# Bringing the tokens of expert pairs 1 to 7 by an indirect transfer and turning them, in place of one-hot products

## The chip, the cores and the metric

The kernel runs on one core of one Trainium2 chip. The metric is the device time of one execution in microseconds (us), the median of several executions. All data are fp32. "PE" is TensorE's matmul side and "PEld" its weight load, "DVE" VectorE, "ACT" ScalarE, "POOL" GpSimd, "SP" SyncE. An fp32 matmul shows as two records in the trace, a transpose (a matmul against the identity) as one.

## What is computed

A backbone of four layers (Fourier mixing, neighbourhood attention, gMLP, Mamba-2 SSD) serves 128 context tokens and 128 latent tokens, 256 rows of 1024 channels. After each mixer comes a mixture of experts, and it is this part that the change is about:

```python
def hier_moe(h, w_gr, b_gr, w_er, b_er, w_gate, w_up, w_down):
    t = h.reshape(-1, D_MODEL)
    ...                                  # softmax over 4 groups, top 1; over its 4 experts, top 2
    combine = jnp.einsum('tk,tke->te', w, sel)          # weight of each token for each of 16 experts
    hg = jnp.einsum('td,edf->tef', t, w_gate)
    hu = jnp.einsum('td,edf->tef', t, w_up)
    act = jax.nn.silu(hg) * hu * combine[:, :, None]
    return jnp.einsum('tef,efd->td', act, w_down).reshape(h.shape)
```

Each token is taken by two of the 16 experts. An expert has three matrices of 1024x512 (gate, up, down), 2.1 MB each.

## The kernel before

Experts are worked in 8 pairs (x = 0 to 7), and each expert has room for 64 tokens (CAP), so a pair has 128 slots; a rare overflow has its own path (`spilled`), which these inputs don't take. `xn` (128 x 2 x 1024) holds the 256 token rows of the layer's MoE; `route` (L1497 on) gives `place`, the slot of each token in each expert, and `w16`, its weight.

For a pair, DVE makes two 256x128 one-hot matrices (`build_onehot`, L1537): `onehot` (token t is in slot j) and `onehot_w` (the same times the weight). PE's `gather(x)` (L977) forms the pair's tokens, channels on partitions, as products of `xn` with `onehot`: 8 blocks of channels x 2 blocks of tokens, 16 matmuls of 128x128 (L986) into PSUM banks 4 and 5, and then turns `onehot_w` with two transposes (L991) into bank 3. ACT's `gathered(x)` (L1342) copies the banks to `xg` (two copies, L1347) and `ghT` (L1349).

PE's order within a layer is written out in the loop at L1096. Iteration x is: gate product of pair x (`gate_product`), up product (`up_product`; both are `pair_rows`, L1004), down product of pair x-1 (L1039), four transposes of the activated values (`act_transposes`, L1024), `gather(x+1)`, and `scatter(x-1)` (L1055), which multiplies the down product by `ghT` and so puts the rows back on their tokens. DVE multiplies gate and up (`activated`, L1737), then scales and adds the scattered rows to `hid` (`add_rows`, L1746 and L1750), then builds the one-hots of pair x+2. After iteration 7 come the down product and scatter of pair 7.

The weights come from DRAM on SP's queue, one 2 MB load after the other in a fixed order (`LOADS`: G0 G0 U0 U0 G1 G1 U1 U1 D0 D0 G2 G2 U2 U2 D1 D1 ..., two experts each), into seven rooms of 2 MB: four of `ring`, two at the end of `arena`, and one made of halves of `gate` and `acc` (two transfers of 1 MB, L433). `load` (L390) first waits until the product that last read the room is done (`room_free`, L374; the wait and the transfer are on L393), so at most seven matrices are in the rooms or on their way. A product waits for both of its matrices (`arrive`). "D6.1" below is the down matrix of the second expert of pair 6.

POOL issues the few small transfers (gate rows, constants, states of layer 3, `final_g` at L561) and computes only in layer 3's mixer; in the MoE parts it has nothing to do.

Of the kernel before, what the change touches and what calls it, by code (L numbers as in the profile page):

```python
# [18 lines left out]
FP32 = mybir.dt.float32  # L19
# [137 lines left out]
def build(nc, a, o):  # L157

    ctx = ExitStack()
    with ctx:  # L160
# [34 lines left out]
        spilt = sb("spilt", [P, E + 1])  # L195
        ovi = ctx.enter_context(nc.sbuf_tensor("ovi", [P, 1], mybir.dt.int32))
# [14 lines left out]
        onehot = carve(2048, S, P)  # L211
        onehot_w = carve(2304, S, P)
# [109 lines left out]
        onehot_ready, gt_mm, gt_ev = sem("onehot_ready"), sem("gt_mm"), sem("gt_ev")  # L322
        xg_mm, xg_ev = sem("xg_mm"), sem("xg_ev")
# [134 lines left out]
        def _(pool):  # L458
# [97 lines left out]
            for e in range(2):  # L556
                pool.wait_ge(st_out[e], 32 * SG // 2)
            pool.wait_ge(seg_ready, 2 * S * SG)
            gate_spread(DEPTH - 1, 1)
# [14 lines left out]
        def _(pe):  # L574
# [113 lines left out]
            for n, l in enumerate(LAYERS):  # L688
# [288 lines left out]
                def gather(x):  # L977

                    G = PAIRS * n + x
                    pe.wait_ge(onehot_ready, G + 1)  # L980
                    for t in range(2):
                        pe.wait_ge(xg_ev, 2 * G)
                        for cc in range(4):
                            c = 4 * t + cc
                            for s in range(S):
                                last = nc.tensor.matmul(bank(4 + t, 4, P)[:, cc, :], xn[:, s, c * P:(c + 1) * P], onehot[:, s, :],  # L986
                                                        start=(s == 0), stop=(s == 1))
                        last.then_inc(xg_mm, 1)
                    pe.wait_ge(gt_ev, G)
                    for s in range(S):  # L990
                        last = nc.tensor.transpose(bank(3, S, P)[:, s, :], onehot_w[:, s, :], mat("ident"))  # L991
# [100 lines left out]
                gather(0)  # L1092
                if n < 3:
                    pe.wait_ge(mod_ready, 3 * (n + 1) + 1)
                for x in range(PAIRS):
                    gate_product(x)  # L1096
                    up_product(x)
                    if x:
                        down_product(x - 1)
                    else:  # L1100
                        gather(1)
                    act_transposes(x)
                    if 0 < x < LAST:
                        gather(x + 1)
                    if x:
                        scatter(x - 1)
                    if x == LAST:
# [13 lines left out]
        def _(act):  # L1121
# [57 lines left out]
            for n, l in enumerate(LAYERS):  # L1179
# [162 lines left out]
                def gathered(x):  # L1342
# [5 lines left out]
                    act.wait_ge(gt_mm, G + 1)  # L1348
                    A(ghT[:, x % 3, :], ps[3][:, 0:T], ACT.Copy).then_inc(gt_ev, 1)  # L1349
# [44 lines left out]
        def _(dve):  # L1394
# [13 lines left out]
            dve.wait_ge(pool_chain, EG)  # L1408

# [127 lines left out]
            def build_onehot(n, x):  # L1537

                G = PAIRS * n + x
                if G:  # L1540
                    dve.wait_ge(xg_mm, 2 * G)
                    dve.wait_ge(gt_mm, G)
# [4 lines left out]
                link(V.tensor_tensor(heads(onehot[:, :, :]), slots, of_pair(place), ALU.is_equal))  # L1547
# [325 lines left out]
```

## Time and profile before

| | |
|---|---|
| median of 3 runs | 1901.43 us (1901.33 to 1902.21) |
| the profiled execution, its own time | 1897.69 us |
| its span in the trace | 1895.9 us |
| PE busy | 1768.6 us, 93% |
| DVE, ACT, POOL busy | 28%, 19%, 5% |
| DRAM read / written | 608.34 MB / 4.33 MB |
| mean granted TensorE clock | 0.962 |

The profiled execution's own time is 1.8 us above its span, and 3.7 us below the median. The four MoE parts lie at about 138 to 371, 571 to 804, 1049 to 1282 and 1643 to 1876 us of the span. Busy tenths in the page are of 40 slices of 47 us. "DMA share" is the mean busy share of the core's 16 DMA engines; it can read slightly over 1 where packets overlap.

### The profile page before, as it was taken

The numbers are of one execution on the slowest core, as the hardware profiler recorded it, in microseconds if no ns is written. First come the engines' busy times: TensorE is split into PE (matmuls) and PEld (weight loads), VectorE is DVE, ScalarE is ACT, GpSimd is POOL, SyncE is SP. The second block draws the span as 40 slices with busy tenths as digits, with TensorE's granted clock in tenths as the row PEclk, the third lists the DMA queues.
The fourth block names the chain that finished last, engine by engine and source line by source line (L and its number), as shares of the span: only waits on it lengthen the run. The fifth ranks groups of instructions, "written<-read, shape, count | busy, mean of one in ns | idle before, by whom it ended". The sixth has DMA issues, their size and how long they took to land.

```text
span 1895.9 us, 20913 instructions
## 1 busy us (share of the span) xinstructions
PE 1768.6 (93%) x8794; PEld 939.6 (50%) x8794; DVE 526.8 (28%) x1149; ACT 361.9 (19%) x669; POOL 101.8 (5%) x171
## 2 busy tenths in 40 slices
PE   5999999899999999999889999999999979899995
PEld 2454344376554343366345444337785654544341
DVE  1131121310530221310032122224346871312123
ACT  2031111110421011121102111013224631211111
POOL 1000000000000000000000000000005730000000
PEclk9989999999899999999989999999999979799998
DMA  9999999997379999897436999989844735399991
GB/s 385 368 380 429 427 429 428 393 352 275 101 311 382 429 428 429 335 360 292 172 134 264 382 428 429 429 335 335 327 141 150 217 122 222 149 429 427 429 428 78
DMA packets 92850, 614.10 MB, mean 324 GB/s; under 512 B 7504, under 2 KB 7728, under 8 KB 51408
## 3 DMA queue, kind: packets, MB, share of 16 engines
q1 hardware_dynamic: 85584, 585.36, 76.1%
q0 software_dynamic: 7168, 27.33, 4.5%
q8 instruction: 74, 1.21, 0.3%
q14 instruction: 24, 0.20, 0.0%
HBM read 608.34 MB, written 4.33 MB: 323 GB/s over the span
## 4 chain that ended last, share of the span: by engine, by line
PE 86%; DVE 5%; DMA 3%; ACT 3%; issue 2%; POOL 0%; SPq 0%; DVEq 0%; ACTq 0%; POOLq 0%
PE psum L1004 23%; PE psum L589 15%; PE psum L582 12%; PE psum L1039 12%; PE psum L986 6%; PE psum L1055 6%; PE psum L632 4%; DMA ring<-in_ada_w 3%; PE psum L955 1%; PE psum L911 1%; PE psum L1024 1%; ACT arena L1347 1%; DVE arena L1682 1%; PE psum L673 1%; PE psum L655 1%
## 5 line engine op out<-in xcount | busy, mean ns | idle before, releaser
L1004 PE MATMUL psum<-ring,arena 128*64 128x512 f32 x1152 | 342.9, 594 | 0.0
L582 PE MATMUL psum<-at,ring 128*128 128x256 f32 x1024 | 224.4, 380 | 0.0
L582 PEld LDWEIGHTS psum<-at,ring 128*128 128x128 f32 x1024 | 193.5, 190 | 30.3 <-issue 2.9
L1004 PE MATMUL psum<-arena 128*64 128x512 f32 x608 | 190.0, 594 | 0.0
L1004 PEld LDWEIGHTS psum<-ring,arena 128*64 128x64 f32 x1152 | 107.9, 137 | 165.2 <-issue 165.2
L1746 DVE TENSOR_TENSOR outtmp<-psum,gate 128x512 f32<-128x512 f32 x128 | 87.7, 686 | 345.0 <-PE psum L1055 345.0
L1039 PE MATMUL psum<-ring,arena 128*64 128x512 f32 x624 | 183.1, 593 | 0.0
L589 PE MATMUL psum<-ring,at 128*128 128x512 f32 (+1 forms) x416 | 171.5, 569 | 0.4 <-DVE at L1600 0.4
L1055 PE MATMUL psum<-arena 128*128 128x512 f32 x256 | 117.6, 602 | 25.0 <-ACT arena L1347 14.3
L589 PE MATMUL psum<-ring,arena 128*128 128x512 f32 x288 | 127.3, 604 | 6.4 <-DVE arena L1622 5.7
L1737 DVE TENSOR_TENSOR arena<-arena,psum 128x512 f32<-128x512 f32 x32 | 34.0, 1064 | 356.7 <-PE psum L1004 356.7
L986 PE MATMUL psum<-arena,xn 128*128 128x128 f32 x1024 | 123.4, 280 | 3.7 <-issue 3.7
L986 PEld LDWEIGHTS psum<-arena,xn 128*128 128x128 f32 x1024 | 120.0, 196 | 7.2 <-issue 7.2
L589 PEld LDWEIGHTS psum<-ring,at 128*128 128x128 f32 x416 | 75.5, 190 | 85.7 <-issue 84.2
L1354 ACT ACTIVATE arena<-psum 128x1024 f32<-128x1024 f32 x32 | 32.7, 1023 | 411.6 <-PE psum L1039 411.6
L1039 PEld LDWEIGHTS psum<-ring,arena 128*64 128x64 f32 x624 | 58.1, 137 | 92.1 <-issue 92.1
L1004 PEld LDWEIGHTS psum<-arena 128*64 128x64 f32 x608 | 59.1, 137 | 87.0 <-issue 87.0
L632 PE MATMUL psum<-ring,condT 128*32 128x512 f32 x688 | 89.5, 654 | 11.0 <-DMA ring<-in_ada_w 10.4
L589 PEld LDWEIGHTS psum<-ring,arena 128*128 128x128 f32 x288 | 55.7, 194 | 76.5 <-issue 69.7
L1039 PE MATMUL psum<-arena 128*64 128x512 f32 x272 | 91.5, 592 | 0.0
L1750 DVE TENSOR_TENSOR hid<-hid,outtmp 128x512 f32<-128x512 f32 x128 | 88.6, 692 | 4.4
L1055 PEld LDWEIGHTS psum<-arena 128*128 128x128 f32 x256 | 46.0, 189 | 80.3 <-issue 66.7
(248 smaller groups left out, 1610.9 us busy)
## 6 DMA issues: line engine op xcount, KB each, us to landing
ring<-in_ada_w SPq DMA_DIRECT2D x43, 2048.0 KB, 10.0
ring<-in_moe_w_down SPq DMA_DIRECT2D x39, 2048.0 KB, 17.2
ring<-in_moe_w_up SPq DMA_DIRECT2D x38, 2048.0 KB, 13.9
ring<-in_moe_w_gate SPq DMA_DIRECT2D x34, 2048.0 KB, 15.7
arena<-in_moe_w_gate SPq DMA_DIRECT2D x22, 2048.0 KB, 12.3
arena<-in_moe_w_down SPq DMA_DIRECT2D x17, 2048.0 KB, 15.8
arena<-in_moe_w_up SPq DMA_DIRECT2D x16, 2048.0 KB, 14.5
ring<-in_ssd_w_in SPq DMA_DIRECT2D x12, 2048.0 KB, 9.9
```

What stands on the lines that cost most here:

```text
L582: last = nc.tensor.matmul(dst, slot(k)[:, c, m * P:(m + 1) * P], src[:, c, :], start=(c == 0), stop=(c == nk - 1))
L589: last = nc.tensor.matmul(dst, src[:, c0 + c, s * P:(s + 1) * P], slot(k)[:, wc0 + c, 0:cols], start=(start and c == 0), stop=(stop and c ...
L632: last = nc.tensor.matmul(ps[7][32 * g:32 * g + 32, :], condp[:, 2 * q + c, :], slot_rows(k)[:, c, g * SLOT_COLS:(g + 1) * SLOT_COLS], sta ...
L655: last = nc.tensor.matmul(turned[:, g0:g1, m, :], adarow[r0:r1, m * P:(m + 1) * P], chosen, start=True, stop=True)
L986: last = nc.tensor.matmul(bank(4 + t, 4, P)[:, cc, :], xn[:, s, c * P:(c + 1) * P], onehot[:, s, :], start=(s == 0), stop=(s == 1))
L1004: last = nc.tensor.matmul(ps[b][e * CAP:(e + 1) * CAP, :], rows, slot_half(k + e, 4, h)[:, c, :], start=(h == 0 and c == 0), stop=(h == 1 ...
L1039: last = nc.tensor.matmul(ps[6 + j][e * CAP:(e + 1) * CAP, :], actT[:, 2 * h + c, e * CAP:(e + 1) * CAP], slot_half(k + e, 2, h)[:, c, j * ...
L1055: nc.tensor.matmul(ps[row_bank(x, i)][:, :], ghT[:, x % 3, s * P:(s + 1) * P], ysb[:, x % 2, j * SLOT_COLS:(j + 1) * SLOT_COLS], start=Tru ...
L1354: A(ysb[:, x % 2, :].rearrange("p (j n) -> p j n", j=2), psum[:, 6:8, :], ACT.Copy).then_inc(y_ev, 1)
L1737: V.tensor_tensor(actv[:, 0, :].rearrange("p (c q) -> p q c", c=FF // P), turned(sgl[:, 0, :]), turned(ps[1]), ALU.mult)\
L1746: V.tensor_tensor(outtmp[:, j, :], ps[row_bank(x, i)][:, :], gate[:, 1, s, cols], ALU.mult).then_inc(out_scaled, 1)
L1750: last = V.tensor_tensor(hid[:, s, cols], hid[:, s, cols], outtmp[:, j, :], ALU.add)
```

## The change

For pairs 1 to 7 the product with the one-hot is replaced. After `xn` is complete, POOL writes it to a DRAM scratch (`xrows`, 1 MB, one for each layer). For each pair x from 1, POOL then fetches the 128 rows that the pair's slots name from `xrows` by an indirect transfer (0.5 MB) into `xn[:, x % 2, :]`, and PE turns them with 8 transposes (`turned_rows`). The row numbers come from PE and DVE: `prepare(x)` on PE turns `onehot_w` as before and adds two matmuls of `onehot` with a column of token numbers (`tokid`), DVE copies the result to `idx` as int32 (`prepared`) and also takes over the copy to `ghT` from ACT. Pair 0 keeps its product (`gather_first`). `onehot` and `onehot_w` get a second buffer, `prepare` and `prepared` move to other places in the loops: on PE `prepare(1)` stands behind `gate_product(0)`, `prepare(x+2)` at the end of iteration x. POOL's wait for the indirect transfer of pair x is for `idx` of x and for the reads of pair x-2's rows (pair 0's product for x = 1). The last gate spread of layer 3 and the load of `final_g` stand around these transfers on POOL's queue.

```diff
--- before.py
+++ after.py
@@ -193,6 +193,9 @@
         place = sb("place", [P, S, E])
         wspill = sb("wspill", [P, S, E])
         spilt = sb("spilt", [P, E + 1])
+        tokid = sb("tokid", [P, S])
+        idx = ctx.enter_context(nc.sbuf_tensor("idx", [P, PAIRS], mybir.dt.int32))
+        xrows = [nc.dram_tensor(f"xrows{i}", (T, D), FP32, kind="Internal").ap() for i in range(DEPTH)]
         ovi = ctx.enter_context(nc.sbuf_tensor("ovi", [P, 1], mybir.dt.int32))
         arena = sb("arena", [P, ARENA])
 
@@ -208,8 +211,8 @@
 
 
         xg = carve(0, 2, DC, P)
-        onehot = carve(2048, S, P)
-        onehot_w = carve(2304, S, P)
+        onehot = [carve(2048, S, P), carve(6912, S, P)]
+        onehot_w = [carve(2304, S, P), carve(7168, S, P)]
         ghT = carve(2560, 3, T)
         ysb = carve(3328, 2, D)
         sgl = carve(5376, 1, FF)
@@ -320,6 +323,7 @@
         tok_mm, tok_ev = sem("tok_mm"), sem("tok_ev")
         sel_ready, pos_mm, ov_known = sem("sel_ready"), sem("pos_mm"), sem("ov_known")
         onehot_ready, gt_mm, gt_ev = sem("onehot_ready"), sem("gt_mm"), sem("gt_ev")
+        xn_saved, idx_ready, rows_in = sem("xn_saved"), sem("idx_ready"), sem("gathered_rows_in")
         xg_mm, xg_ev = sem("xg_mm"), sem("xg_ev")
         sg_ready, act_ready, actT_mm, actT_ev = sem("sg_ready"), sem("act_ready"), sem("actT_mm"), sem("actT_ev")
         y_ev, out_mm = sem("y_ev"), sem("out_mm")
@@ -553,10 +557,19 @@
                         if u + 2 < S * SG:
                             pool.wait_ge(seg_ready, 2 * (u + 1))
                             spread_rows(u + 2)
-            for e in range(2):
-                pool.wait_ge(st_out[e], 32 * SG // 2)
-            pool.wait_ge(seg_ready, 2 * S * SG)
-            gate_spread(DEPTH - 1, 1)
+                if l == 3:
+                    for e in range(2):
+                        pool.wait_ge(st_out[e], 32 * SG // 2)
+                    pool.wait_ge(seg_ready, 2 * S * SG)
+                    gate_spread(n, 1)
+                pool.wait_ge(tok_ev, 4 * (n + 1))
+                pool.dma_start(xrows[n].rearrange("(s p) c -> p s c", p=P), xn[:, :, :]).then_inc(xn_saved, 16)
+                pool.wait_ge(xn_saved, 16 * (n + 1))
+                for x in range(1, PAIRS):
+                    pool.wait_ge(idx_ready, LAST * n + x)
+                    pool.wait_ge(xg_mm, 2 * (PAIRS * n + max(1, x - 1)))
+                    pool.indirect_dma_start(xn[:, x % 2, :], None, xrows[n], bass.IndirectOffsetOnAxis(idx[:, x:x + 1], 0))\
+                        .then_inc(rows_in, 16)
             pool.wait_ge(slot_done, AT[DEPTH - 1, f"U{LAST - 1}.1"] + 1)
             pool.dma_start(finalg[:, 0, :], a["final_g"].partition_broadcast(P)).then_inc(finalg_in, 16)
             for s in range(S):
@@ -974,21 +987,40 @@
                 if n < 3:
                     ada_turned(n + 1, 0)
 
-                def gather(x):
-
-                    G = PAIRS * n + x
+                def gather_first():
+
+                    G = PAIRS * n
                     pe.wait_ge(onehot_ready, G + 1)
                     for t in range(2):
                         pe.wait_ge(xg_ev, 2 * G)
                         for cc in range(4):
                             c = 4 * t + cc
                             for s in range(S):
-                                last = nc.tensor.matmul(bank(4 + t, 4, P)[:, cc, :], xn[:, s, c * P:(c + 1) * P], onehot[:, s, :],
+                                last = nc.tensor.matmul(bank(4 + t, 4, P)[:, cc, :], xn[:, s, c * P:(c + 1) * P], onehot[0][:, s, :],
                                                         start=(s == 0), stop=(s == 1))
                         last.then_inc(xg_mm, 1)
+
+                def turned_rows(x):
+
+                    G = PAIRS * n + x
+                    pe.wait_ge(rows_in, 16 * (LAST * n + x))
+                    pe.wait_ge(xg_ev, 2 * G)
+                    for t in range(2):
+                        for cc in range(4):
+                            c = 4 * t + cc
+                            last = nc.tensor.transpose(bank(4 + t, 4, P)[:, cc, :], xn[:, x % 2, c * P:(c + 1) * P], mat("ident"))
+                        last.then_inc(xg_mm, 1)
+
+                def prepare(x):
+
+                    G = PAIRS * n + x
+                    pe.wait_ge(onehot_ready, G + 1)
                     pe.wait_ge(gt_ev, G)
                     for s in range(S):
-                        last = nc.tensor.transpose(bank(3, S, P)[:, s, :], onehot_w[:, s, :], mat("ident"))
+                        last = nc.tensor.transpose(bank(3, S, P)[:, s, :], onehot_w[x % 2][:, s, :], mat("ident"))
+                    if x:
+                        for s in range(S):
+                            last = nc.tensor.matmul(ps[3][:, T:T + 1], onehot[x % 2][:, s, :], tokid[:, s:s + 1], start=(s == 0), stop=(s == 1))
                     last.then_inc(gt_mm, 1)
 
                 def pair_rows(x, w, b):
@@ -1089,21 +1121,26 @@
                     pe.wait_ge(v_added, 33 * n + 2 * E + 1)
 
                 pe.wait_ge(tok_ev, 4 * (n + 1))
-                gather(0)
+                gather_first()
+                prepare(0)
                 if n < 3:
                     pe.wait_ge(mod_ready, 3 * (n + 1) + 1)
                 for x in range(PAIRS):
                     gate_product(x)
+                    if x == 0:
+                        prepare(1)
                     up_product(x)
                     if x:
                         down_product(x - 1)
                     else:
-                        gather(1)
+                        turned_rows(1)
                     act_transposes(x)
                     if 0 < x < LAST:
-                        gather(x + 1)
+                        turned_rows(x + 1)
                     if x:
                         scatter(x - 1)
+                    if x + 2 < PAIRS:
+                        prepare(x + 2)
                     if x == LAST:
                         pe.wait_ge(ov_known, n + 1)
                         flag = pe.value_load(ovi[0:1, 0:1], min_val=0, max_val=1)
@@ -1345,8 +1382,6 @@
                     for t in range(2):
                         act.wait_ge(xg_mm, 2 * G + t + 1)
                         A(xg[:, x % 2, 4 * t:4 * t + 4, :], bank(4 + t, 4, P), ACT.Copy).then_inc(xg_ev, 1)
-                    act.wait_ge(gt_mm, G + 1)
-                    A(ghT[:, x % 3, :], ps[3][:, 0:T], ACT.Copy).then_inc(gt_ev, 1)
 
                 def y_evicted(x):
 
@@ -1406,6 +1441,8 @@
             dve.wait_ge(mats_in, 16)
             dve.wait_ge(x_in, 32)
             dve.wait_ge(pool_chain, EG)
+            link(V.tensor_reduce(tokid[:, 0:1], mat("t_gt"), AX.X, ALU.add))
+            link(V.tensor_scalar(tokid[:, 1:2], tokid[:, 0:1], float(P), None, ALU.add))
 
             def root_input(col_in, col_out, width, signal):
 
@@ -1537,15 +1574,23 @@
             def build_onehot(n, x):
 
                 G = PAIRS * n + x
-                if G:
-                    dve.wait_ge(xg_mm, 2 * G)
-                    dve.wait_ge(gt_mm, G)
+                if x == 2:
+                    dve.wait_ge(xg_mm, 2 * (PAIRS * n + 1))
+                if G > 1:
+                    dve.wait_ge(gt_mm, G - 1)
                 shape = [P, S, 2, CAP]
                 heads = lambda v: v.rearrange("p s (e j) -> p s e j", e=2)
                 of_pair = lambda v: v[:, :, 2 * x:2 * x + 2].unsqueeze(3).to_broadcast(shape)
                 slots = mats[:, MAT_AT["iota"], 1:CAP + 1].unsqueeze(1).unsqueeze(1).to_broadcast(shape)
-                link(V.tensor_tensor(heads(onehot[:, :, :]), slots, of_pair(place), ALU.is_equal))
-                V.tensor_tensor(heads(onehot_w[:, :, :]), heads(onehot[:, :, :]), of_pair(w16), ALU.mult).then_inc(onehot_ready, 1)
+                link(V.tensor_tensor(heads(onehot[x % 2]), slots, of_pair(place), ALU.is_equal))
+                V.tensor_tensor(heads(onehot_w[x % 2]), heads(onehot[x % 2]), of_pair(w16), ALU.mult).then_inc(onehot_ready, 1)
+
+            def prepared(n, x):
+
+                dve.wait_ge(gt_mm, PAIRS * n + x + 1)
+                if x:
+                    V.tensor_copy(idx[:, x:x + 1], ps[3][:, T:T + 1]).then_inc(idx_ready, 1)
+                V.tensor_copy(ghT[:, x % 3, :], ps[3][:, 0:T]).then_inc(gt_ev, 1)
 
             for n, l in enumerate(LAYERS):
                 if n == 0:
@@ -1775,13 +1820,18 @@
 
                 dve.wait_ge(gate_in, 16 * (2 * n + 2))
                 build_onehot(n, 1)
+                prepared(n, 0)
                 for x in range(PAIRS):
+                    if x == 0:
+                        prepared(n, 1)
+                    if x + 2 < PAIRS:
+                        build_onehot(n, x + 2)
                     activated(x)
                     if x:
                         for i in range(4):
                             add_rows(x - 1, i)
                     if x + 2 < PAIRS:
-                        build_onehot(n, x + 2)
+                        prepared(n, x + 2)
                     if x == LAST:
                         dve.wait_ge(ov_known, n + 1)
                         flag = dve.value_load(ovi[0:1, 0:1], min_val=0, max_val=1)
```

## Rows read from the trace of the kernel before

**Rows 1.** The page: busy tenths of the DMA engines and what they moved.
```profile
DMA  9999999997379999897436999989844735399991
GB/s 385 368 380 429 427 429 428 393 352 275 101 311 382 429 428 429 335 360 292 172 134 264 382 428 429 429 335 335 327 141 150 217 122 222 149 429 427 429 428 78
...
q0 software_dynamic: 7168, 27.33, 4.5%
```

**Rows 2.** The page: the chain that ended last, shares of the span.
```profile
PE psum L1004 23%; PE psum L589 15%; PE psum L582 12%; PE psum L1039 12%; PE psum L986 6%; PE psum L1055 6%; PE psum L632 4%; DMA ring<-in_ada_w 3%; PE psum L955 1%; PE psum L911 1%; PE psum L1024 1%; ACT arena L1347 1%; DVE arena L1682 1%; PE psum L673 1%; PE psum L655 1%
```

**Rows 3.** The chain in order of time, layer 0, one iteration: start, length, what.
```profile
244.83 13.88 PE psum L1004 x64
258.72 6.87 PE psum L1039 x32
265.58 0.59 PE psum L1024 x4
266.17 3.59 PE psum L986 x32
...
270.63 3.67 PE psum L1055 x8
```

**Rows 4.** Three stretches: busy time of each engine, clock, DMA share, GB/s.
```profile
61.00:65.00 4.00, 3.40 (x16) 0.79 (x20) 0.00 (x0) 0.00 (x0) 0.00 (x0) 0.50 1.03 421
650.00:680.00 30.00, 29.33 (x148) 12.70 (x146) 7.58 (x13) 3.58 (x6) 0.00 (x0) 1.00 1.01 428
1823.00:1835.00 12.00, 11.24 (x71) 6.33 (x67) 1.07 (x1) 2.98 (x5) 0.54 (x1) 1.00 1.03 436
```

**Rows 5.** DMA totals: 170 to 343, 586 to 773.2, and 1658.1 to 1846.6 us.
```profile
DMA packets 5810, 74.03 MB, mean 428 GB/s; under 512 B 646, under 2 KB 646, under 8 KB 646
...
DMA packets 6172, 79.36 MB, mean 424 GB/s; under 512 B 688, under 2 KB 688, under 8 KB 688
...
DMA packets 6367, 80.71 MB, mean 428 GB/s; under 512 B 704, under 2 KB 704, under 8 KB 832
```

**Rows 6.** Layer 1, U1.1 and D6.1: issue, and time from issue to landing.
```profile
L393 SPq DMA_DIRECT2D arena<-in_moe_w_up x1: 328/328/328, 578.2 to 578.2; - x1
...
DMA to landing us min/median/max: 7.8/7.8/7.8
...
L393 SPq DMA_DIRECT2D ring<-in_moe_w_down x1: 328/328/328, 757.5 to 757.5; - x1
...
DMA to landing us min/median/max: 15.6/15.6/15.6
```

**Rows 7.** D6.1 of layer 0 (its second half) and of layer 3, the same.
```profile
L433 SPq DMA_DIRECT2D acc<-in_moe_w_down x1: 435/435/435, 324.9 to 324.9; - x1
...
DMA to landing us min/median/max: 16.6/17.7/18.8
...
L393 SPq DMA_DIRECT2D ring<-in_moe_w_down x1: 328/328/328, 1829.8 to 1829.8; - x1
...
DMA to landing us min/median/max: 16.8/16.8/16.8
```

**Rows 8.** The chain: starts of pair 6's down product, layers 0, 1 and 3.
```profile
347.13 6.89 PE psum L1039 x32
...
780.09 6.89 PE psum L1039 x32
...
1852.48 6.89 PE psum L1039 x32
```

**Rows 9.** The load of final_g on POOL, in layer 3's MoE: issue, time to landing.
```profile
L561 POOL DMA_DIRECT2D arena<-in_final_g x1: 541/541/541, 1823.2 to 1823.2; - x1
...
DMA to landing us min/median/max: 11.7/11.7/11.7
```

**Rows 10.** The chain: the router's products, 128x20, layer 1.
```profile
552.80 4.30 PE psum L955 x32
```

**Rows 11.** DVE in order of time, layer 0: the last addition of pair 2's rows.
```profile
247.00 0.69 DVE L1750 TENSOR_TENSOR hid<-hid,outtmp 128x512 f32<-128x512 f32 x1
```

## The prediction

> **What bounds the kernel now.** I read the page's summary of the chain first: PE carries it, and the product that the change replaces, L986, is 6% of the span by itself [rows 2]. That invites the estimate "PE gets shorter, so the kernel does". So I next laid the chain of one MoE iteration beside the DMA engines in the same stretch. The iteration is PE without a gap: 13.88 us of gate and up product, 6.87 of down product, 0.59 of transposes, 3.59 of L986 and 3.67 of scatter after a gap of 0.87; with the next start at 274.30 it lasts 29.47 us [rows 3]. In those 29.47 us six matrices of 2.097 MB must come, 12.58 MB, which is 427 GB/s. And the page's DMA row stands at 9 with 427 to 429 GB/s in exactly these slices [rows 1].
>
> Is 427 what PE asks for, or all that the DMA engines can give? The reader is to see three things. First, the rate doesn't change with the asker: while PE mostly waited for the first weights, at 61 to 65 us with the clock at half, it was 421 with a share of 1.03; in the MoE it is 428 at 1.01 [rows 4]. Second, loads queue up. U1.1 of layer 1 was issued when the DMA queue was nearly empty and landed after 7.8 us; D6.1 of the same layer took 15.6 [rows 6], in layer 0 18.8, in layer 3 16.8 [rows 7]: each had two or three others of 4.9 us (2.097 MB at 428 GB/s) ahead of it. Third, from U1.1's landing in layer 1 (586.0) to D6.1's (757.5 + 15.6 = 773.1) 38 loads came in 187.1 us, at 424 GB/s, in layers 0 and 3 the rate was 428 [rows 5]. So in the MoE two resources are full at once: PE sets the end, and the transfers run only a few us ahead of it. How many is read by setting starts against landings: pair 6's down product began at 347.13, 780.09 and 1852.48 [rows 8]; its last matrix had landed at 343.7, 773.1 and 1846.6. The slack is 3.4, 7.0 and 5.9 us; layer 2 shows the same pattern as layer 1, with 6.6. It is the smallest at the second down matrix of every pair, because that is the last of a pair to come and the earliest to be needed.
>
> **The change part by part.**
>
> *Removed from PE.* For 7 pairs in each of 4 layers, 32 records of L986, 3.59 us [rows 3], become 8 transposes. L1024's four take 0.59 us, so eight take 1.2. Less: 2.4 us a pair.
>
> *Added to PE.* Two matmuls with one column, four records. The nearest are the router's, 32 records in 4.30 us, 0.13 each: 0.5 us [rows 10]. ACT's two copies of `xg` ran under L986's 3.59 us; under 1.2 us the second one is bare before the scatter. The gap of 0.87 before the scatter held one copy and a handoff [rows 3]; I count it once more, an estimate. PE's iteration is then 29.47 - 2.4 + 0.5 + 0.9 = 28.5 us, 1.0 less; bounds 0.1 less (if copies and small matmuls cost twice that) and 1.9 less (if the copies stay hidden).
>
> *Added to the DMA engines.* For each pair 128 rows of 4 KB, 0.524 MB: at 428 GB/s 1.22 us. The trace shows no indirect transfer. Its bounds: at the 436 GB/s of the stretch in which `final_g`, the same 0.524 MB from DRAM by POOL's queue, went beside the loads, 1.20 [rows 4]; at what POOL's queue gave over the span, 27.33 MB for 4.5% of 1895.9 us = 85.3 us, so 320 GB/s, 1.64 [rows 1]. That queue's mean holds many small rows, so I take the value next to the first, 1.22. Seven pairs: 8.5 us a layer. The scratch write of 1.05 MB is 2.45 us once a layer.
>
> *What that makes of a pair.* The DMA engines now need 29.4 + 1.2 = 30.6 us for an iteration for which PE would need 28.5. The bound moves from PE to the transfers, and PE's gain is worth nothing from the point where the slack is used up. Rooms don't ease this: seven are in use already, and a faster PE frees them earlier only for a queue that is never empty.
>
> *Where it ends in each layer.* The last matrix with little slack is D6.1: when it lands, PE still has pair 6's down product, the scatter and pair 7's down product to do, 6.9 + 0.6 + 0.9 + 3.7 = 12.1 us as before [rows 3], in which D7.0 and D7.1 (9.8 us) land. So the layer's end moves by the amount by which D6.1 lands later than the down product began before.
> - Layer 0: the queue is full from the start, so the scratch write counts: 2.45 + 8.5 - 3.4 = +7.6 us.
> - Layers 1 to 3: the queue ran empty just before U1.1 was issued (at 578.2, landing 7.8 us later), so the scratch write, earlier than that, is hidden; if that pause weren't there it would cost 2.45 each. The 38 loads then go with a full queue at 428 GB/s, 186.2 us where layer 1 took 187.1 [rows 5, 6]. Layer 1: 8.5 - 7.0 - 0.9 = +0.6. Layer 2, alike: 8.5 - 6.6 - 0.9 = +1.0. Layer 3: 188.5 us for the same loads and `final_g` (1.2), so 8.5 - 5.9 - 1.1 = +1.5.
>
> Sum: 7.6 + 0.6 + 1.0 + 1.5 = +10.7 us. The profiled execution's 1897.7 us (1.8 above its span) would become 1908.4; the median lies 3.7 above the profiled one, so 1912.1.
>
> *Moved or waited for.* POOL's queue now waits in the MoE for `idx` and for PE's reads. Behind these waits stand the next layer's small loads, which wait for the layer's last rows anyway, and `final_g`, needed at the very end: nothing. In pair 1 the rows come late. Its `idx` is ready only about 1 us after the gate product, and PE wants the rows after the up product, about 6 us later. The one analog, `final_g`, landed 11.7 us after its issue [rows 9]. So PE waits about 5 us once a layer, and its path to D6.1 is 4 us later (5 less the 1 that this turn saves too) less 6 iterations of 1.0. That is 2 us earlier than before, while D6.1 lands 0.6 to 7.6 us later: the wait is covered by the slower transfers. Were it not for them, it would take 4 us a layer off PE's gain. DVE gets ACT's 128x256 copy and a tiny one, under 0.5 us a pair on an engine 28% busy: free; `tokid` is two instructions once.
>
> The Trainium skill, "DMA: Bandwidth & Descriptors", section "Queues, rings and completion order", says that a DMA engine takes turns between the queues that have work, a whole packet of descriptors at a time. By it a row transfer waits for one weight load (4.9 us) rather than for all that are queued, which agrees with the 11.7 us of [rows 9] against the 15.6 to 18.8 of queued loads [rows 6, 7]; the sum doesn't change.
>
> **The rivals.**
>
> *A. PE is the bound after all, and the transfers fit (faster).* If the engines could give well over 440 GB/s, the rows would be hidden and each layer gain 6 x 1.0, less some 1 us for pair 1: 5 us a layer, 20 in all, 1881. For it: PE never waits for weights in the MoE now, and nothing before proves a rate that wasn't asked for. Against: 421 GB/s when PE stood waiting, and queued loads of 15 to 19 us.
>
> *B. A second queue lifts the total rate a little (about no change).* At the 436 GB/s of the one such stretch, 1823 to 1835 us [rows 4], 38 loads and 7 row transfers (83.4 MB) need 191.2 us against 187.1, so in layers 1 to 3 D6.1 lands about 2 to 3 us before it was needed, and PE's own path (2 us earlier) sets the end; layer 0 loses 191.2 + 2.4 - 186.2 - 3.4 = 4.0. Sum about -2: 1899. Against: `final_g`'s stretch is 12 us long, and single slices without it reach such values too. The Trainium skill, same page, section "Where 436 GB/s comes from", puts the ceiling of the core's 16 ports at 435 GB/s. By it this rival is the result; the 428 of [rows 5], over stretches of 170 us and more with a full queue, lie 1.6% under it.
>
> *C. The rows come late in every pair (much slower).* `idx` of pair x+2 is copied behind `add_rows`, whose last instruction ends 2.9 us after the gate product's start (247.7 against 244.83) [rows 3, 11]; the turn comes 21.3 us after that start (266.17), plus about 2 us that PE now waits for weights. So an indirect transfer may take about 20 us from its issue. It is expected at 11.7 plus POOL's longer issue. From 20 us on, each us more costs 6 pairs x 4 layers = 24 us; at 22 us, 48 us more: 1960.
>
> *D. The row transfers are dear.* At 1.64 us each, 28 x 0.42 = 12 us more, and 0.8 for the write: 1925. This is the upper end of the forecast's own mechanism.
>
> **How the numbers follow.** Forecast, transfers become the bound, with D as its upper end: 0.72; A 0.09; B 0.11; C 0.08. Its own range is 1905 to 1925. Under 0.2% (3.8 us) is about what a measurement of this kernel can't tell from no change. The forecast lies below that with 0.05, and B is about at its edge: it gives 0.05 to faster and 0.06 to same. So faster 0.14, same 0.11 (B 0.06 and the forecast's 0.05), slower 0.75 (0.67 and C). The range takes in B at 1899 with a little below and D with a little above, 1896 to 1928; it leaves out A and C, 0.17.
>
> **What would show it.** In the changed kernel's trace: L986's successor at about 1.2 us a pair and a PE iteration of work of 28.5; the page's DMA row still at 9 with no more than 430 GB/s in the MoE, while POOL's queue has some 19 MB more; PE idle before the down product, put down to the DMA of `in_moe_w_down`, of about 2 us an iteration; iterations of 30.6 us, reached sooner in layer 0 than in the others; and PE's wait for the rows in pair 1 alone. The layers' ends should be 7 to 8 us later in layer 0 and 0 to 2 in the others. Wrong it would be if PE didn't wait for down matrices (A or B), if the rate rose to 436, or if PE waited at the turns in every pair (C).

## The result

The changed kernel takes 1930.65 us in the median of four runs (1928.62 to 1932.55) against 1901.38 for the kernel before: a ratio of 1.0163, 95% interval 1.0142 to 1.0184. It is 29 us slower. The forecast was 1912, in a range up to 1928: the direction was right, the size was not, and the time lies above the range.

The profiled execution took 1928.62 us. Its page, the lines that answer to [rows 1] and [rows 2]:

```profile
span 1926.8 us, 19895 instructions
PE 1728.4 (90%) x8234; PEld 897.5 (47%) x8234; DVE 540.5 (28%) x1211; ACT 348.3 (18%) x637; POOL 132.7 (7%) x203
...
GB/s 389 353 376 428 426 426 427 417 361 294 93 314 364 426 428 425 395 365 305 174 134 268 381 427 427 425 395 332 328 132 157 213 111 223 207 405 424 428 426 111
...
q0 software_dynamic: 12288, 46.20, 7.0%
...
PE 64%; DMA 25%; DVE 5%; ACT 3%; issue 2%; POOL 0%; SPq 0%; POOLq 0%; DVEq 0%; ACTq 0%
PE psum L602 15%; DMA ring<-in_moe_w_down 14%; PE psum L1071 12%; PE psum L595 12%; PE psum L1036 9%; PE psum L645 4%; DMA acc<-in_moe_w_down 3%; DMA xn<-xrows,idx 2%; DMA arena<-in_moe_w_down 2%; PE psum L1087 2%; DMA ring<-in_fnet_w_o 2%; PE psum L968 1%; PE psum L924 1%; PE psum L999 1%; DMA ring<-in_ada_w 1%
```

PE has 40 us less to do (1728.4 against 1768.6) and the kernel is slower. The chain (the work that ended last, followed back) says where: transfers were 3% of it and are now 25%, most of them the down matrices. The rate in the full MoE slices did not rise, 424 to 428 GB/s, although POOL's queue now moves 46.20 MB instead of 27.33. In this kernel L1036 is the gate and up product (L1004 before), L1071 the down product (L1039), L1087 the scatter (L1055), L1011 the turn of the rows.

The chain in order of time (start, length, what), in layer 0, beside [rows 3]:

```profile
205.56 6.89 PE psum L1071 x32
...
212.46 22.81 DMA ring<-in_moe_w_down
...
235.41 8.80 PE psum L1071 x32
...
244.22 21.77 DMA arena<-in_moe_w_down
```

Where the chain before was PE without a gap, it now goes from one down matrix to the next: each is issued when the last down product frees a room, lands 22 us later, and the down product starts 0.14 us after it. From one down product to the next it takes 30.7 us in this layer, once the first two pairs are through.

The table gives, for the profiled execution of each kernel, how long after the first gate product of a layer pair 7's down product began (before: 138.22 to 359.44 us in layer 0). The rest of the kernel took 1011.0 us before and 1013.5 after; over the profiled executions of all the runs below it lies between 1009 and 1019 us, so a run's table and its time can differ by some us.

| us after the layer's first gate product | layer 0 | layer 1 | layer 2 | layer 3 | sum |
|---|---|---|---|---|---|
| before | 221.2 | 221.2 | 221.2 | 221.3 | 884.9 |
| after | 230.1 | 226.8 | 226.8 | 229.6 | 913.3 |
| after less before | +8.9 | +5.6 | +5.6 | +8.3 | +28.4 |
| forecast | +7.6 | +0.6 | +1.0 | +1.5 | +10.7 |

Layer 0 came near; of the 17.7 us that the forecast lacks, 16.4 are in layers 1 to 3.

### The profile page after: what moved, and what is told of

The parts are those of the page before. It is cut to its first block, busy times and chain, and to the rows that moved or that the text cites. A ratio compares the mean times of both kernels' runs of the same rounds, so it can differ in the third digit from the quotient of the medians.

```text
span 1926.8 us, 19895 instructions
## 1 busy us (share of the span) xinstructions
PE 1728.4 (90%) x8234; PEld 897.5 (47%) x8234; DVE 540.5 (28%) x1211; ACT 348.3 (18%) x637; POOL 132.7 (7%) x203
## 3 DMA queue, kind: packets, MB, share of 16 engines
q0 software_dynamic: 12288, 46.20, 7.0%
## 4 chain that ended last, share of the span: by engine, by line
PE 64%; DMA 25%; DVE 5%; ACT 3%; issue 2%; POOL 0%; SPq 0%; POOLq 0%; DVEq 0%; ACTq 0%
PE psum L602 15%; DMA ring<-in_moe_w_down 14%; PE psum L1071 12%; PE psum L595 12%; PE psum L1036 9%; PE psum L645 4%; DMA acc<-in_moe_w_down 3%; DMA xn<-xrows,idx 2%; DMA arena<-in_moe_w_down 2%; PE psum L1087 2%; DMA ring<-in_fnet_w_o 2%; PE psum L968 1%; PE psum L924 1%; PE psum L999 1%; DMA ring<-in_ada_w 1%
## 5 line engine op out<-in xcount | busy, mean ns | idle before, releaser
L1036 PE MATMUL psum<-ring,arena 128*64 128x512 f32 x1152 | 345.2, 596 | 0.0
L1071 PE MATMUL psum<-ring,arena 128*64 128x512 f32 x624 | 192.2, 618 | 23.7 <-DMA ring<-in_moe_w_down 14.9
L1036 PE MATMUL psum<-arena 128*64 128x512 f32 x608 | 190.7, 595 | 0.5 <-DMA arena<-in_moe_w_up 0.5
L1036 PEld LDWEIGHTS psum<-ring,arena 128*64 128x64 f32 x1152 | 108.0, 137 | 156.6 <-issue 156.3
L1087 PE MATMUL psum<-arena 128*128 128x512 f32 x256 | 117.6, 602 | 40.6 <-ACT arena L1384 31.4
L1071 PEld LDWEIGHTS psum<-ring,arena 128*64 128x64 f32 x624 | 62.4, 142 | 119.1 <-issue 119.1
L1036 PEld LDWEIGHTS psum<-arena 128*64 128x64 f32 x608 | 59.6, 137 | 82.3 <-issue 82.2
L1071 PE MATMUL psum<-arena 128*64 128x512 f32 x272 | 95.0, 607 | 3.1 <-DMA ring<-in_moe_w_down 2.1
L1087 PEld LDWEIGHTS psum<-arena 128*128 128x128 f32 x256 | 46.0, 190 | 95.9 <-issue 82.3
L1407 ACT ACTIVATE arena<-psum 128x512 f32<-128x512 f32 x32 | 19.1, 597 | 327.8 <-PE psum L1036 327.8
L571 POOL DMA_INDIRECT xn<-xrows,idx x28 | 27.5, 983 | 702.1 <-DVE idx L1592 687.3
```

What stands on the lines that cost most here:

```text
L571: pool.indirect_dma_start(xn[:, x % 2, :], None, xrows[n], bass.IndirectOffsetOnAxis(idx[:, x:x + 1], 0))\
L1036: last = nc.tensor.matmul(ps[b][e * CAP:(e + 1) * CAP, :], rows, slot_half(k + e, 4, h)[:, c, :], start=(h == 0 and c == 0), stop=(h == 1 ...
L1071: last = nc.tensor.matmul(ps[6 + j][e * CAP:(e + 1) * CAP, :], actT[:, 2 * h + c, e * CAP:(e + 1) * CAP], slot_half(k + e, 2, h)[:, c, j * ...
L1087: nc.tensor.matmul(ps[row_bank(x, i)][:, :], ghT[:, x % 3, s * P:(s + 1) * P], ysb[:, x % 2, j * SLOT_COLS:(j + 1) * SLOT_COLS], start=Tru ...
```

## Where they are: pair 1

The chain in layer 1, from the end of pair 0's gather:

```profile
582.54 7.02 PE psum L1036 x32
589.55 0.37 PE psum L1020 x2
589.92 0.35 PE psum L1023 x4
590.28 0.02 issue
590.30 0.17 DVE idx L1592
...
591.22 11.52 DMA xn<-xrows,idx
602.74 0.04 issue
602.78 0.47 PE psum L1011
```

This is the row wait that the forecast expected: gate product, the numbers of the rows, 0.9 us to POOL's issue, 11.52 us for the transfer. PE had finished its up product 5.5 us before. The forecast did not follow two things. First, the clock fell to half during the wait and stayed there for 6.8 us in each layer, of which the wait hid 1.2 to 2.9. So the turn that followed took 1.97 us (the line below, from the order of time), where E1's turn of pair 2 in the same layer took 1.04 at full clock, and pair 1's gate product came later still:

```profile
602.78 1.97 PE L1011 MATMUL psum<-mats,xn 128*128 128x128 f32 x8 [5.50 <-DMA xn<-xrows,idx]
```

Second, and more: what a late PE does to the weights. Stretches of layer 1 (columns: stretch, PE, PEld, DVE, ACT and POOL busy, clock, DMA share, GB/s), two of after and, last, one of before:

```profile
592.00:602.00 10.00, 5.28 (x26) 1.54 (x22) 1.03 (x1) 0.00 (x0) 0.48 (x1) 0.98 0.99 408
612.00:622.00 10.00, 10.00 (x48) 3.25 (x46) 0.45 (x1) 0.60 (x1) 0.00 (x0) 1.00 0.83 321
...
591.00:601.00 10.00, 10.00 (x48) 3.30 (x46) 0.00 (x0) 0.60 (x1) 0.00 (x0) 1.00 1.00 425
```

At 612 to 622 us the rate is 321 GB/s: the queue ran empty. The issue of pair 2's second gate matrix, a room that only pair 1's gate product frees, in after:

```profile
L437 SPq DMA_DIRECT2D gate<-in_moe_w_gate x1: 328/328/328, 614.6 to 614.6; - x1
L437 SPq DMA_DIRECT2D acc<-in_moe_w_gate x1: 432/432/432, 615.0 to 615.0; - x1
DMA to landing us min/median/max: 5.0/6.0/7.1
...
L397 SPq DMA_DIRECT2D ring<-in_moe_w_gate x1: 432/432/432, 597.7 to 597.7; - x1
DMA to landing us min/median/max: 17.3/17.3/17.3
```

In the kernel before its two halves landed 7.6 and 9.7 us after their issue, behind other loads; here 5.0 and 7.1. The matrix before it, the last two lines, had landed at 597.7 + 17.3 = 615.0, just when this one was being issued. So the order is: the rows land late, pair 1's gate product is late, its rooms come free late, and the DMA engines, the resource that now counts, lose some 3 us. From pair 3 on PE waits for every down matrix up to pair 6's, so nothing in the layer makes these up.

## The experiments

Two theories stood against each other: (1) late rows of pair 1 starve the weight queue, and a row transfer costs its bytes; (2) a row transfer costs more than its bytes in every pair. A third is that PE's part of the change costs what it saves.

### E1: the same transfers, pair 1's issued earlier

```diff
                 gather_first()
                 prepare(0)
+                prepare(1)
...
-                    if x == 0:
-                        prepare(1)
```

> The changed kernel with one move: PE does prepare(1) right behind prepare(0), before the first gate product, so that the indirect transfer of pair 1 can be issued some 7 us earlier; the same bytes and the same instructions. Theory 1 (pair 1's rows come late, PE stands still, frees no rooms, and in layers 1 to 3 the weight queue runs empty for about 4 us): PE's wait for the rows falls from about 6 us to under 1.5 in each layer, the gap in the weight queue is gone, layers 1 to 3 end 4 us earlier each, layer 0 stays; the moved turn costs PE 1 to 1.5 us a layer, which the transfers hide. Time 1916 to 1920 us. Theory 2 (a row transfer costs the DMA engines more than its bytes, about 1.9 us instead of 1.2, in every pair): nothing gained, 1929 to 1936 us.

Measured: 1929.15 us (1927.98 to 1929.22), ratio to before 1.0153 (1.0136 to 1.0169), only 1.5 us less than after. By the time alone theory 2 would have it. The trace says otherwise. Two stretches of E1's layer 1, which hold pair 1's gate and up product and pair 0's down product:

```profile
604.00:614.00 10.00, 10.00 (x50) 3.40 (x48) 0.54 (x2) 0.60 (x1) 0.62 (x1) 1.00 1.01 423
614.00:624.00 10.00, 10.00 (x49) 3.19 (x46) 1.06 (x1) 0.01 (x1) 0.00 (x0) 1.00 1.00 426
```

PE did not wait and the queue stayed full, where after had fallen to 321 GB/s. From U1.1's landing to D6.1's it took 195.6 us in layer 1 and 195.6 in layer 2, where after took 198.4 and 198.8: the 3 us were won. Part of them was lost again at the end of each layer:

```profile
775.66 22.50 DMA ring<-in_moe_w_down
...
798.29 8.80 PE psum L1071 x32
...
798.50:802.00 3.50, 3.50 (x12) 1.27 (x10) 0.00 (x0) 0.00 (x0) 0.00 (x0) 0.59 0.95 403
```

The down product of pair 6, the one that the end of the layer waits for, took 8.80 us instead of 7.1 (E1's chain, and a stretch of it below). The granted clock was 0.59 there: at 1.2 GHz for most of it. The clock dropped for 3.4 us at a time, in or just behind PE's waits for down matrices, at every second pair in E1's layers. Where the drop falls into the middle of a layer, PE's next wait for a matrix is shorter by as much (1.1 us instead of 2.7 in layer 1), so it costs nothing; where it falls on pair 6, it costs 1.5 to 1.7 us. In E1 it did in all four layers, in after in layer 3 alone. With 231.1, 225.6, 225.9 and 225.8 us (sum 908.4) E1 gained 4.9 us against after in the table's stretches: 9 from the queue (layer 3: 196.8 us where after took 199.8), less some 5 through the clock. That this does not show in the time has a second reason, which the expectation had put down as hidden by the transfers. The moved turn stands ahead of the first gate product, from which the table counts. From pair 0's gather to that product the four layers took 27.5 us where after took 20.8: 1.1 to 1.35 us in each for the turn, the small products and the wait for DVE's copy, and 1.6 in layer 2 through the clock. E1's chain in layer 1, between the gather and the gate product:

```profile
585.55 0.43 DVE arena L1592
...
586.12 0.41 PE psum L1020 x2
586.53 0.34 PE psum L1023 x4
```

Counted from the gather, E1's four layers are 1.8 us longer than after's. So E1 shows what fills the queue again, by the landings; it does not show it by the time.

### E2: pair 1 by products

```diff
+FIRST = (2, 2, 2, 2)
...
-                for x in range(1, PAIRS):
+                for x in range(FIRST[n], PAIRS):
...
                 def turned_rows(x):
 
+                    if x < FIRST[n]:
+                        gather_product(x)
+                        return
```

> The changed kernel, but pair 1 is gathered by products as before, so that only pairs 2 to 7 come by indirect transfer (6 a layer). Theory 1: no wait of PE for rows anywhere, no gap in the weight queue (4 us in each of layers 1 to 3), one transfer of 1.2 us less in every layer: 1930.7 - 12 - 5 = 1913 to 1915 us. Theory 2 (1.9 us a transfer): 4 x 1.9 = 8 us less, 1923 us.

Measured: 1917.59 us (1910.45 to 1920.47), ratio 1.0106 (1.0089 to 1.0123): 13 us less than after, where theory 1 expected 16 to 17 and theory 2 eight. The MoE parts: 230.0, 222.8, 223.1, 223.8, sum 899.7, which is 13.6 less than after; layers 1 to 3 give 13.5 of it, 4.0, 3.7 and 5.8 (1.7 of the 5.8 is the clock, which in after's layer 3 dropped on pair 6). By theory 1 a layer gains the 2.8 to 3.2 us of the queue and one transfer, 1.2. Layer 0 gained nothing by its missing transfer, and no run says why. Pair 6's down product in layer 1, at full clock:

```profile
765.86 22.13 DMA ring<-in_moe_w_down
...
788.13 7.10 PE psum L1082 x32
```

### E3: the transfers alone

```diff
+                pool.dma_start(xrows[n].rearrange("(s p) c -> p s c", p=P), xn[:, :, :]).then_inc(xn_saved, 16)
+                pool.wait_ge(xn_saved, 16 * (n + 1))
+                pool.wait_ge(idx_ready, 1)
+                for x in range(1, PAIRS):
+                    pool.wait_ge(onehot_ready, PAIRS * n + x + 1)
...
+                    pool.indirect_dma_start(spare[:, :], None, xrows[n], bass.IndirectOffsetOnAxis(idx[:, 0:1], 0))\
+                        .then_inc(rows_in, 16)
```

> The kernel before, with the change's transfers and nothing else of it: the scratch write after xn is complete and seven indirect transfers of 128 rows a layer into a spare buffer that nobody reads, at the times of the one-hots; all products stay, and the row numbers are constants. PE's work is as before and waits for no rows. Theory 1 (bytes at 428 GB/s against the slack of the down matrices): what the forecast's sum said, 7.6 + 0.6 + 1.0 + 1.5, so 1910 to 1914 us. Theory 2 (1.9 us a transfer): 54 + 2.5 us of transfers less 23 us of slack, about 1935 us. If the transfers had room beside the loads: 1901 us.

Measured: 1921.08 us (1918.42 to 1923.14), ratio 1.0114 (1.0096 to 1.0132). Between the theories: 7 us above the end of the forecast's sum, 14 under theory 2. This run weighs the terms of the sum without PE's part. DMA totals from U1.1's landing to D6.1's in layer 1:

```profile
DMA packets 7151, 83.58 MB, mean 427 GB/s; under 512 B 800, under 2 KB 800, under 8 KB 1612
```

The rate is that of [rows 5], with POOL's queue in it: the row transfers take their bytes' share, and the total does not rise. The four layers took 9.9, 2.6, 2.8 and 2.6 us more than before, 17.9. U1.1 to D6.1 was 195.8 us in layer 1 against 187.1, 8.7 us more; layers 2 and 3 took 9.1 and 7.8 more. The mean is 8.5, what the forecast priced seven transfers at. It is a little more for each, because only some six and a half of the seven (3.33 MB of 3.67 on POOL's queue in layer 1) fall into the stretch: some 1.35 us instead of 1.22. What was not right is "the 38 loads then go with a full queue, 186.2 us". E3 alone couldn't tell this from a dearer transfer, but E4 can: without any row transfer, and with PE waiting for its matrices from pair 3 on, its loads took 187.4 us where before took 187.2. The trace of the kernel before held the answer too. Its layer 2 took the same 187.2 us as layer 1 and had no rate to gain (DMA totals, 1064.3 to 1251.5 us):

```profile
DMA packets 6364, 80.15 MB, mean 428 GB/s; under 512 B 704, under 2 KB 704, under 8 KB 704
```

The 0.9 us a layer that the forecast gave back did not exist. The landing of U1.1 moved 0.5 us in layer 1 as well.

### E4: the turns alone

```diff
-                pool.dma_start(xrows[n].rearrange("(s p) c -> p s c", p=P), xn[:, :, :]).then_inc(xn_saved, 16)
-                pool.wait_ge(xn_saved, 16 * (n + 1))
...
-                    pool.indirect_dma_start(xn[:, x % 2, :], None, xrows[n], bass.IndirectOffsetOnAxis(idx[:, x:x + 1], 0))\
-                        .then_inc(rows_in, 16)
...
-                    pe.wait_ge(rows_in, 16 * (LAST * n + x))
```

> The changed kernel without the scratch write, the indirect transfers and the wait for them: PE turns what stands in xn, so pairs 1 to 7 work on wrong rows. PE, DVE and ACT do all that the change gives them. PE's path is then 1.0 us shorter in a pair, 7 a layer, but the weight loads can't come faster than they did: the gain ends with the slack, 3.4 us in layer 0 and 6 to 7 in the others, 23 at most; 1879 to 1884 us, with small waits of PE for down matrices at the end of each layer. If PE's part of the change costs more than it saves (theory 3), 1901 us or more.

Measured: 1880.94 us (1878.30 to 1887.92), ratio 0.9905 (0.9877 to 0.9933). Theory 3 falls: PE's half of the change is worth 19 us, and it ends where the slack ends. Its MoE parts are 219.5, 214.9, 216.6 and 216.5 us (in layer 2 the clock dropped on pair 6, 1.7 us). Layer 0, with the smallest slack, gained 1.7, and from pair 3 on each down product of layer 1 began 0.1 us after its matrix, without a single row transfer. While the slack lasted, an iteration of this kernel was (layer 1):

```profile
589.06 13.88 PE psum L1031 x64
602.94 6.89 PE psum L1066 x32
...
609.86 1.02 ACT arena L1384
610.88 0.45 ACT arena L1408
...
611.73 0.63 ACT arena L1379
...
612.49 3.67 PE psum L1082 x8
616.16 0.22 PE psum L1015 x2
616.38 0.34 PE psum L1018 x4
616.72 3.58 PE psum L1031 x15
```

That is 27.66 us against 29.47 in [rows 3], so a turned pair saves PE 1.8 us, where the forecast took 1.0 of bounds 0.1 to 1.9. The preparation is 0.22 + 0.34 = 0.56 us, as forecast; ACT's three copies have taken the place of the gather in the chain, and they are shorter than was allowed for.

### E5: half the bytes

```diff
-        xrows = [nc.dram_tensor(f"xrows{i}", (T, D), FP32, kind="Internal").ap() for i in range(DEPTH)]
+        xrows = [nc.dram_tensor(f"xrows{i}", (T, D // 2), FP32, kind="Internal").ap() for i in range(DEPTH)]
...
-                    pool.indirect_dma_start(xn[:, x % 2, :], None,
+                    pool.indirect_dma_start(xn[:, x % 2, 0:D // 2], None,
```

> The changed kernel with half the bytes: the scratch holds only the first 512 channels of each token, and an indirect transfer brings 2 KB of each row instead of 4; the other 512 channels that PE turns are stale. Same number of transfers, same rows, same waits. If what a row transfer costs goes by its bytes (1.2 to 1.3 us for 0.52 MB at 428 GB/s): seven pairs x 0.6 less in each layer, 4.4 us x 4, and 1 to 2 us less from the scratch write in layer 0: about 1911 us, with the gap in the weight queue after pair 1 still there, since the rows of pair 1 wait their turn behind weight packets. If it goes by the number of rows or by the transfer: 1925 to 1930 us. If the half transfer also lands much earlier in pair 1 (under 8 us), 9 us less again: 1902 us.

Measured: 1908.62 us (1906.24 to 1913.53), ratio 1.0054 (1.0035 to 1.0074), 22 us less than after; by bytes alone 1911 was expected. U1.1 to D6.1 took 3.0, 4.6, 5.4 and 6.4 us less than in after in layers 0 to 3, where seven halves by their bytes are 4.3. In layers 1 to 3 part of it is the shorter stand of PE for pair 1's rows, 2.8 to 4.4 us instead of 5.5 to 6.1. So the cost goes by bytes as far as this run can part the two. Layers 1 to 3 ended 4.8, 3.7 and 8.0 us earlier; a clock drop fell on pair 6 in layer 2, and none in layer 3, where after had one.

### E8: layer 0 without the change

`FIRST = (8, 1, 1, 1)` in the form of E2, so that layer 0 has neither scratch write nor row transfers.

> The changed kernel, but layer 0 gathers all its pairs by products (in the changed order of the loops), so it has no scratch write and no row transfers. Layer 0 has the smallest slack, 3.4 us, and its scratch write goes beside a full queue: by the sum of terms it alone costs 8.9 us of the 29. Theory: the layer's pair 7 begins 221 to 224 us after its first gate product instead of 230, the other layers stay: 1921 to 1924 us. If layer 0's loss came from the new order of PE's work: 1929 us.

Measured: 1920.46 us (1917.17 to 1925.99), ratio 1.0121 (1.0098 to 1.0144), 10 us less than after (1921 to 1924 was expected); layer 0's part is 223.0 us instead of 230.1, the others are 226.7, 227.1 and 229.4 as in after. So 7 of layer 0's 9 us are its transfers. How they divide between the scratch write and the rows stays open: against the first gate product, U1.1 of layer 0 landed at 23.2 us in after and 19.0 in the kernel before, but at 22.4 in this run too, which has no such write.

### E6 and E7: only as many turns as the slack pays for

The findings give a rule: a turned pair takes 1.8 us from PE's path and adds 1.2 to 1.3 us to the transfers; with 6 to 7 us of slack the two meet after two pairs. E6 turns pairs 6 and 7 of layers 1 to 3, E7 pairs 5 to 7; all other pairs keep the order of the kernel before.

```diff
+FIRST = (8, 6, 6, 6)
...
+                    if x < FIRST[n]:
+                        gather_product(x)
+                        prepare(x)
+                        return
...
-                    if x + 2 < PAIRS:
+                    if FIRST[n] <= x + 2 < PAIRS:
                         prepare(x + 2)
```

> A version built from the findings: layer 0 as before; in layers 1 to 3 pairs 0 to 5 are gathered by products in the order of the kernel before (their one-hots turned behind the product, ghT copied by ACT), and only pairs 6 and 7 come by indirect transfer and are turned. A turned pair saves PE 1.85 us (the iteration of the turns-alone kernel is 27.6 us against 29.47), a transfer costs the DMA engines 1.3 us, and the slack is 6 to 7 us: down product of pair 6 at 208.8 - 3.7 = 205.1 us after the layer's first gate product, its matrix landed at 202.2 + 0.5 + 2.6 = 205.3. So 3.5 us a layer are gained, 10 us in all, and PE hardly waits: 1889 to 1892 us. If the order of PE's work alone, not the transfers, made the changed kernel slow, this one isn't faster than before: 1899 to 1903 us.

> The same with pairs 5, 6 and 7 turned in layers 1 to 3. PE's path to pair 6's down product is 5.6 us shorter, 203.2, but the matrix lands at 202.2 + 0.5 + 3.9 = 206.6: the transfers are the bound again and 2.2 us a layer are gained, 6 to 7 us in all: 1893 to 1896 us, slower than with two. If the transfers were not the bound, it would be faster than with two, by 1.85 us a layer: 1884 us.

Measured: E6 1891.92 us (1888.07 to 1893.58), ratio 0.996 (0.9945 to 0.9974); E7 1897.13 us (1893.11 to 1901.06), ratio 0.9985 (0.9973 to 0.9998). E6, with six turned pairs in the whole kernel, beats both kernels, by 7.6 us against the kernel before on the same chip. Its layers 1 to 3 are 217.9, 218.1 and 219.1 us, 3.3, 3.1 and 2.2 less than before, and E7's are 219.2, 219.6 and 220.5: the third turned pair costs 1.3 to 1.5 us a layer, as worked out (1.3), but E7's time lies 1 us above what was expected. U1.1 to D6.1 was 3.3 us longer than before for E6's two transfers and 4.5 for E7's three: the third costs its bytes, while the first two cost 0.8 us more than theirs, which no run explains. Pair 6's down product in layer 1, of E6 (PE's own path, which the matrix just met) and then of E7 (behind its matrix):

```profile
763.45 13.88 PE psum L1048 x64
777.33 7.02 PE psum L1083 x32
...
760.47 22.10 DMA ring<-in_moe_w_down
...
782.71 7.10 PE psum L1083 x32
```

In neither did the clock drop in an MoE part.

## Why the prediction was half right

- **PE's gain is worth nothing, the transfers are the bound: right.** Iterations of 30.7 us, 30.6 forecast; full MoE slices at 424 to 428 GB/s; down products 0.1 us behind their matrices from pair 2 on in layer 0 and from pair 3 on in the others. Rivals A and B are out: E3 moved 427 GB/s with two queues, and E4's PE waited for down matrices without any row transfer. At the 436 GB/s of B, E3 would have lost some 4 us, all in layer 0, and not 21.
- **1.22 us a row transfer: right within about a tenth.** 8.5 us for the seven of a layer in E3, as forecast, or some 1.35 for each that falls into the stretch; less by about half in E5. D is out: at 1.64 each it would be 11.5.
- **C, rows late in every pair: out.** They landed 11.2 us after issue in the median (7.0 to 12.5), and PE waited for them in pair 1 alone, four times. POOL's issue took 0.94 us, where `final_g`'s in [rows 9] took 0.54. The 11.2 us are more than the one weight load of 4.9 us that the prediction's reading lets a transfer wait for, and its own 1.2; the rest is not explained.
- **"The wait is covered by the slower transfers": wrong, and the largest error.** PE's wait itself was right, 5 forecast and 5.0 to 6.1 measured. But the step compared PE's path and the transfers as if they ran apart, and took the queue to be "never empty". PE's products free the rooms that the transfers need. The wait, with the half clock behind it, came where the queue was short, and cost the transfers 2.8 to 3.2 us in each of layers 1 to 3 (after against E1, U1.1 to D6.1): 9 us.
- **The return of 0.9 to 1.1 us a layer for a full queue: wrong.** It was read from the 424 GB/s of layer 1 in [rows 5] and given to layer 2 "alike", which already ran at 428 in the same 187.2 us. E4 shows the loads no faster. Three us.
- **Layer 0: +7.6 forecast, +8.9 measured.** The sum was 1.3 us small. It went by other terms than measured: U1.1 landed 4.2 us later against the first gate product and the stretch from there to D6.1 was 7.8 us longer, where 2.45 for the write and 8.5 were forecast.
- **The clock: not in the forecast.** 1.7 us in layer 3 of after, on pair 6's down product, beside its part in the 9 us.
- Of the 17.7 us by which the MoE parts exceed the forecast these are 15. The rest is near what U1.1's landing moved (0.2 to 0.9 us a layer, which E3 shows by itself as 0.5) and no run isolates it. The parts outside the MoE make up the last us.
- **PE's saving** was put at 1.0 us a pair and was 1.8. It changed nothing here, but it is what E6 lives on.

## What to carry to other kernels

When PE and the transfers are both full, work moved from one to the other has to be paid for out of the slack between them. Measure that slack at the load that lands last before its use, price both sides of the move, and take as many units as bring the two together: two pairs of eight, in three of the four layers, gained 0.4%; seven of eight in all four lost 1.6%. And a wait on the engine that isn't the bound is free only if that engine frees no buffers for the one that is.

## What the runs showed of the hardware that was not expected

- The clock can fall although PE never stands for long. With PE idle for 0.8 to 2.8 us before each down product and 1.3 before each scatter, the granted clock fell to 1.2 GHz for 3.4 us at a time, at 89.4, 150.9 and 212.3 us of E1's layer 1. But such waits don't bring it down each time: E2's layer 1, with 2.0 to 2.8 us before each of four down products and the same 1.3, kept the full clock, as its layer 3 did. What decides is open. Two stretches of layer 1, columns as above, the clock being third from the end: E1's, then E2's. E3, whose PE waited 1.2 us at most before a down product of layer 1, showed one such drop in its four MoE parts, E4 one, E6 and E7 none.

```profile
640.00:805.00 165.00, 147.46 (x652) 56.83 (x648) 36.51 (x60) 15.44 (x25) 3.75 (x4) 0.97 1.01 426
...
640.00:800.00 160.00, 141.78 (x641) 55.97 (x638) 37.39 (x62) 16.95 (x27) 3.75 (x4) 1.00 1.00 423
```

- Behind longer waits it fell in every layer: when PE stood 5.0 to 6.1 us for the rows of pair 1 in after, the clock went to half for 6.8 us, and most of that came after the wait, where it slowed PE's work.
- An indirect transfer of 128 rows of 4 KB on a full set of DMA engines landed after 11.2 us, and after 5.0 in E1's layer 1, where it was issued while the weight queue was nearly empty. Around it, at 592 to 598 us, the DMA engines moved 197 GB/s in all, where a full stretch of E1 shows 426.
